# Where a prompt unit's output is turned, and where the first two score steps stand, in an attention trunk on eight cores

## The diff under test

Four things are done in the plan. A latent unit that a prompt unit follows has its transposes put one step later, ahead of a value product but behind the next two scores (list `early`). The copy out of PSUM (`o`) and the normalisation (`on`) become two steps, and a prompt unit's normalisation goes behind the next scores too. The first two score steps of phase 2 are put ahead of the last block's pooling and queries, which then take turns in the two remaining slots (`ring`); the score slots become 1 and 2. `begin2` waits only for the slots that hold no scores.

```diff
-S_SLOTS = (2, 3)
+S_SLOTS = (1, 2)
...
     def stage(k, adds=None, slot=False, **kw):
         if slot:
-            sl = rot[0] % 4
+            sl = ring[rot[0] % len(ring)]
...
         elif b + 1 < N_BLOCKS:
             last["g_sl"] = ((plan[-1]["sl"], plan[-1]["sn"] + 1),)
         else:
+            s_slots = (rot[0] % 4, (rot[0] + 1) % 4)
+            assert s_slots == S_SLOTS, s_slots
+            s_before = [n["s%d" % sl] for sl in s_slots]
+            scores(0)
+            scores(1)
+            ring[:] = [(rot[0] + 2) % 4, (rot[0] + 3) % 4]
+            rot[0] = 0
             pooled(b, u_sl, sb_sl)
         for p in range(3):
             stage("q", {"q": 1}, slot=True, p=p, qt_sl=spots("qt", 1), fold_sl=spots("foldq", 1), **B)
...
-    def tail(f):
-        for k, i, u, h, fin in later.pop(f, []):
-            stage(k, {"m": 1}, i=i, h=h, **u)
+    def tail(f, queue=later):
+        for k, i, u, h, fin in queue.pop(f, []):
+            stage(k, {} if k == "on" else {"m": 1}, i=i, h=h, **u)
...
     stage("begin2")
     stage("load2", **block(1))
-    s_before = [n["s%d" % sl] for sl in s_slots]
-    scores(0)
-    scores(1)
     n_ada = 0
     for f, (i, u, jk) in enumerate(flat):
         last = jk == u["steps"] - 1
         if f % 2 == 0:
             scores(f + 2)
             scores(f + 3)
+            tail(f, early)
         stage("pv", {"unit": 1} if last else {}, f=f, i=i, jk=jk, sl=s_slots[f % 2], sn=f // 2 + s_before[f % 2], end=last, **u)
         tail(f)
         if last:
             stage("o", {"o": 1}, i=i, **u)
-            gap = (2, 4, 5) if u["sample"] and u["b"] < 2 else (5, 7, 9)
+            split = u["sample"] and u["b"] < 2
+            gap = (3, 4, 5) if split else (5, 7, 9)
+            if u["sample"]:
+                stage("on", i=i, **u)
+            else:
+                early[f + 1].append(("on", i, u, 0, False))
             fin = u["hp"] == 1 or u["seq"] == 1
-            later.setdefault(f + gap[0], []).append(("ot", i, u, 0, False))
+            (early if split else later).setdefault(f + gap[0], []).append(("ot", i, u, 0, False))
...
                 elif k == "begin2":
                     for i in range(4):
-                        e.wait_ge(free[i], a["s%d" % i])
+                        if i not in S_SLOTS:
+                            e.wait_ge(free[i], a["s%d" % i])
...
                         ins = e.tensor_copy(out=Oc[:, o0:o0 + w, 0:129], in_=O_bank[o0 // 3][:, 0:w * 130].rearrange("p (a c) -> p a c", a=w)[:, :, 0:129])
                     ins.then_inc(free_o)
+                elif k == "on":
+                    na = 8
                     e.wait_ge(free_o, a["i"] + 1)
                     step(e.reciprocal(out=rl[:, 0:na], in_=Oc[:, 0:na, 128]))
```

## The program it belongs to

```python
q_lat, kv_lat, k_pe, gate_a, pool_in, gate_b = jnp.split(h @ w_in, SPLITS_AB, axis=-1)
q = (rmsnorm(q_lat, q_norm) @ w_uq).reshape(B, T, MLA_HEADS, QK_NOPE + QK_ROPE)
ckv = rmsnorm(kv_lat, kv_norm)
# latent tokens: keys are their own 4096 and 256 cached ones; prompt tokens: their own 256
s = einsum(q_nope, k_nope) + einsum(q_pe, k_pe)
p = softmax(s * sm_scale)
o_a = einsum(p, v)
o_b = multiscale_pool(pool_in, w_pool, pool_scale)
mixed = concatenate([o_a * silu(gate_a), o_b * silu(gate_b)])
x = x + gate * rmsnorm(mixed @ w_out)
...                                            # second layer: chunked gMLP
```

## The kernel as it stood

| | us |
|---|---|
| time, median of 3 runs | 1944.32 |
| lowest and highest run | 1866.19, 2038.14 |
| the profiled execution's own time | 1868.02 |
| its span | 1866.9 |
| TensorE busy in it | 1783.7 (96%) |
| ScalarE busy | 1008.3 (54%) |
| VectorE busy | 923.0 (49%) |

### Its profile

How to read it: one execution, slowest core, us unless ns; L and a number is a source line. 1 busy time by engine, 2 the same in 40 slices (tenths; PEclk the granted TensorE clock), 3 DMA queues, 4 the chain that set the end, 5 groups by cost and what they waited for, 6 DMA issues and landing times.

```text
span 1866.9 us, 34594 instructions; the slowest of 8 cores (1861.8 to 1866.9 us)
## 1 busy us (share of the span) xinstructions
PE 1783.7 (96%) x12645; PEld 922.9 (49%) x12645; DVE 923.0 (49%) x1490; ACT 1008.3 (54%) x1415; POOL 272.3 (15%) x460
## 2 busy tenths in 40 slices
PE   5789999999999999999999999999999999999997
PEld 1344545445555555555555554444444444444443
DVE  3355656522334333311111135777777767777775
ACT  1354555447777777777777765433424434334342
POOL 2211111100000200000000001312313213223130
PEclk9899999999999999999999999999999999999998
DMA  9969897441312983121010003113113022030111
GB/s 249 210 168 248 253 268 215 130 136 47 96 58 78 192 186 102 62 81 52 2 52 1 13 12 102 68 46 113 57 57 113 18 97 81 34 125 35 68 46 45
DMA packets 62841, 187.41 MB, mean 100 GB/s; under 512 B 9427, under 2 KB 20819, under 8 KB 58197
## 3 DMA queue, kind: packets, MB, share of 16 engines
q1 hardware_dynamic: 51462, 167.05, 27.8%
q0 software_dynamic: 9776, 18.04, 6.3%
q10 hardware_dynamic: 1440, 0.12, 0.1%
HBM read 153.62 MB, written 47.49 MB: 108 GB/s over the span
## 4 chain that ended last, share of the span: by engine, by line
PE 82%; DVE 6%; DMA 4%; issue 3%; POOL 3%; ACT 2%; SPq 1%; DVEq 0%; ACTq 0%; POOLq 0%
PE ps L789 40%; PE ps L957 14%; PE ps L971 13%; PE ps L954 8%; PE ps L861 3%; DMA sb_ada_f<-w_ada0s 1%; DVE sb_z L1486 1%; POOL sb_epsd L1496 1%; POOL sb_rstd L1498 1%; DMA sb_W_piT<-w_piT 1%; ACT sb_junk L1061 1%; PE ps L934 1%; DMA sb_x1b<-xs 1%; PE ps L1041 1%; DVE sb_h1T L1432 1%
## 5 line engine op out<-in xcount | busy, mean ns | idle before, releaser
L1136 ACT ACTIVATE sb_PT<-ps 128x1024 bf16<-128x1024 f32 x552 | 535.4, 1021 | 163.5 <-PE ps L954 163.4
L957 PE MATMUL ps<-sb_q,sb_ckvT 128*128 128x512 bf16 x1088 | 327.8, 383 | 3.2 <-DVE sb_qb L1344 2.0
L971 PEld LDWEIGHTS ps<-sb_ckv_aug,sb_PT 128*128 128x128 bf16 x4416 | 275.9, 98 | 76.6 <-issue 13.8
L971 PE MATMUL ps<-sb_ckv_aug,sb_PT 128*128 128x129 bf16 x4416 | 304.2, 220 | 4.4 <-DVE sb_Oc L1350 2.8
L789 PE MATMUL ps<-sb_h1T,sb_W_inc 128*128 128x512 bf16 x1280 | 282.8, 379 | 0.0
L1496 POOL TENSOR_SCALAR sb_epsd<-sb_ms 128x1 f32<-128x1 f32 (+1 forms) x150 | 66.4, 442 | 1091.7 <-ACT sb_junk L1061 1089.3
L1350 DVE COPY sb_Oc<-ps 128x387 f32<-128x387 f32 (+1 forms) x60 | 27.2, 510 | 368.6 <-PE ps L971 368.6
L789 PEld LDWEIGHTS ps<-sb_h1T,sb_W_inc 128*128 128x128 bf16 x1280 | 124.1, 98 | 143.9
L1061 ACT ACTIVATE sb_junk<-ps 128x1024 bf16<-128x1024 f32 (+2 forms) x160 | 106.9, 675 | 151.6 <-PE ps L789 111.5
L954 PE MATMUL ps<-sb_q,sb_kpeT 64*128 64x512 bf16 x1088 | 167.0, 383 | 0.0
L789 PE MATMUL ps<-sb_W_inc,sb_h1T 128*128 128x512 bf16 x640 | 141.9, 382 | 11.8 <-DVE sb_z L1486 8.6
(11 more groups left out here) (165 smaller groups left out, 1966.1 us busy)
## 6 DMA issues: line engine op xcount, KB each, us to landing
sb_ada_s<-w_ada SPq DMA_DIRECT2D x32, 512.0 KB, 5.1
sb_x<-xs SPq DMA_DIRECT2D x6, 2048.0 KB, 21.7
sb_xT<-xsT SPq DMA_DIRECT2D x6, 2048.0 KB, 14.4
sa_d<-sb_sa SPq DMA_DIRECT2D x8, 1024.0 KB, 23.0
sb_sa<-sa_d SPq DMA_DIRECT2D x8, 1024.0 KB, 8.8
sb_x3a<-xs SPq DMA_DIRECT2D x16, 512.0 KB, 5.9
sb_x3b<-xs SPq DMA_DIRECT2D x16, 512.0 KB, 6.1
ys<-sb_x3a SPq DMA_DIRECT2D x16, 512.0 KB, 3.4
```

The costliest lines, as they stand in the source:

```text
L957: ins = e.matmul(out, ckvT[:, j * 128:(j + 1) * 128], q_[:, h0 + h, p0:p0 + w], start=not rope_first, stop=rope_first)
L971: ins = e.matmul(O_acc(n0 + n_), P_[:, c:c + 128], ckv_aug[:, j, 0:129], start=new and (n0 + n_) % 3 == 0, stop=(a["end"] or not a["sample ...
L1136: e.activation(out=PT[:, a["f"] % 4], in_=SL[a["sl"]][:], func=AF.Exp, scale=SM_SCALE).then_inc(free[a["sl"]])
```

## Timing with the edit

The kernel needs nearly the same time, 0.33% less.

The changed kernel takes 1861.84 us (median of 17 runs) and the kernel before 1867.6 us (median of 17 runs); the ratio is 0.9967, 95% interval 0.996 to 0.9975, which is 6.2 us less (4.7 to 7.5). Some runs of either kernel take some per cent longer, with a lower clock on the cores of one die; two of the three runs that gave the 1944.32 us ahead are of that kind, and the ratios leave them out, which the plain medians do not. The profiled execution's time is 1862.44 us and its span 1861.4 us.

What follows compares the result with a forecast made beforehand. TensorE, busy 1783.7 us or 96% of the span, was taken to bound the kernel. From 1868 us, 5.6 us at the prompt units and 1.5 us at the border were taken off, giving 1861 us, range 1854 to 1868.

Steps and rivals of the forecast that it cites:

- Only TensorE's stops count: Where the change acts TensorE bounds the kernel, 96% of the span busy, so only places where it stops can gain.
- The prompt units, 4 x 1.4 us: At the four prompt units following a sample unit, nearly all of about 1.5 us idle each is won, 5.6 us.
- Its reading of the gap: Between last prompt product and next product, 448.27 to 452.89: 1.2 to 1.3 us scores, 0.61 us transposes, about 1.5 idle.
- The reason given, the order on VectorE: At prompt units, VectorE's 1.35 us of copies run ahead of the transposed copy and prompt's normalisation, under the scores.
- The border, 1.5 us between -2 and +4: Between the phases, early scores hide table load and first two exponentials; query copy and two-slot waits remain; balance 1.5 us.
- The way to the other side: Pooling and queries queue behind exponentials, matmuls at half speed, nothing won at prompts: about 1875 us; slower given 0.02.

## Looking back

### Why the prediction was right

The measured outcome is 1861.84 us against 1867.6 us, ratio 0.9967 (0.996 to 0.9975). Its main cause is that TensorE nearly stops waiting at the four prompt units, each of two steps, that follow a latent unit. The change made there alone shortened the way from the last gates of phase 1 to the last value product by 5.2 us in the median of the cores (708.0 to 702.8 us) and gave the ratio 0.9967 (0.9942 to 0.9992). The two early score steps at the border between the phases alone gave 2.1 us in the same measure; their ratio, 0.9981 (0.996 to 1.0002), is not clear of 1.

The forecast was 1861 us, from 1868 us less 5.6 us at the prompt units and 1.5 us at the border.

- Only TensorE's stops count. This held: its busy time is 1783.7 us before and 1784.8 us after, and the span is 5.5 us shorter (1866.9 to 1861.4 us).
- The prompt units, 4 x 1.4 us. Before, TensorE waited at them 3.0 us for the normalised output and 2.8 us for the copies out of PSUM. From the last prompt product to the next product it was 4.62 us and is 3.24 us, so 1.38 us each. Of the 5.8 us of waits 0.8 us is left, as each next product still waits 0.2 us for those copies. With the first score steps already early, the span of the value products falls from 695.3 us to 690.1 us, 5.2 us; the term was 0.4 us too large. Its reading of the gap was loose: the scores in it take 1.7 us and not 1.2 to 1.3, partly beside the transposes. The waits shown, 0.74 and 0.70 us, bear out the 1.4.
- The reason given, the order on VectorE. The forecast had the copies out of PSUM run ahead of the transposed copy and of the prompt's normalisation, under the scores. The trace of the kernel after shows this order at the first prompt unit: the copies at 448.31 us, the transposed copy at 449.72, the normalisation from 450.32. What it did not say is that two moves are needed, the transposes behind the next scores and the prompt's normalisation behind them too. With the prompt's normalisation put back right behind its copies, and a second buffer so that this could be done, the 3.0 us and most of the 2.8 us still went, but the value-weight matmuls waited 6.0 us for the transposed copy, which now stood behind the normalisation; the ratio was 1.0 (0.9979 to 1.0021). With the transposes put back ahead of the scores and the normalisation left late, all 5.8 us of waits came back.
- The border, 1.5 us between -2 and +4, the early scores hiding the first exponentials and the last block's steps waiting for two slots in place of four. The first exponentials and their table load of 1.28 us left the path (the wait of 1.2 us is gone), the last query copy is still waited for (2.0 us before, 1.6 us now), and the two slots brought the foreseen wait for a pooling copy, 1.5 us. Where the clock stays at its full level the balance of this is 0.4 us (20.84 to 20.47 us from the gates to the fifth pair of products). The median, with the cores whose clock falls, moved by 2 us (22.43 to 20.48 us), since the fall shows on five cores before and on three after. The forecast counted the slow clock only against the change, so that its 1.5 us lies near the measured 2 us is in part luck.
- The way to the other side, pooling and queries queued behind the exponentials with matmuls at half speed. On the profiled core its mechanism was there: eight query matmuls took 3.40 us, where eight took 1.89 us before. But it replaced a slow stretch of the kernel before, from about 399.8 to 406.6 us, and was the shorter of the two.

The forecast has no term for what comes behind the last value product, and there 1.5 us were lost again (765.3 to 766.9 us in the median of the cores), so of 7.3 us 5.8 us reach the end; the times say 6.2 us (4.7 to 7.5). The loss goes with the granted clock. Over the six kernels profiled, cores that spend 7 us at the lower level there need 764.0 us, those with 12 to 13 us 765.1 to 765.7, those with 19.5 to 19.7 us 766.5 to 767.2, and the others, with 10.4 or with 15.6 to 16.4 us, 765.5 to 767.1. Whether the change brings about the longer slow time, or these executions happened to have it, no run shows.

### What to carry to other kernels

Where one engine sets the time, list its waits one by one with their counts; at the prompt units the part of them that the reorder could cover was a good forecast, 5.6 us for 5.2 measured. Work put behind something else must be followed through the helper engine's own queue: putting the transposes behind the scores paid only because the prompt's normalisation was put behind their copy as well. With either move alone the value products took 696.4 and 695.3 us from first to last, against 690.1 us with both and 695.3 us with neither. And a gain inside a kernel has to be followed to its end: here 1.5 of 7.3 us were lost again behind the last value product.

### What the runs showed of the hardware that was not expected

At the border TensorE's granted clock fell on some cores and not on others in the same execution. Each line below is a stretch of the profiled core: its start and end and its length in us; the busy time, with the number of instructions, of TensorE, its weight loads, VectorE, ScalarE and GpSimd; the granted clock as a share of full speed; the DMA engines' busy share and GB/s. In the kernel before:

```profile
396.00:399.40 3.40, 1.08 (x6) 0.36 (x6) 2.66 (x4) 1.28 (x2) 0.00 (x0) 1.00 0.00 0
399.40:402.50 3.10, 2.60 (x8) 0.35 (x8) 0.00 (x0) 1.80 (x2) 0.00 (x0) 0.56 0.63 182
402.50:406.00 3.50, 2.85 (x9) 0.65 (x10) 0.00 (x0) 2.34 (x3) 0.00 (x0) 0.50 0.74 105
406.00:407.20 1.20, 1.20 (x18) 1.20 (x17) 0.00 (x0) 1.11 (x2) 0.62 (x1) 0.75 0.90 191
407.20:412.00 4.80, 4.80 (x51) 2.74 (x49) 0.00 (x0) 3.38 (x5) 0.00 (x0) 1.00 0.79 162
```

and in the kernel after, on its profiled core:

```profile
392.00:393.80 1.80, 1.80 (x11) 0.56 (x10) 0.00 (x0) 1.04 (x2) 0.00 (x0) 1.00 0.00 0
393.80:397.80 4.00, 2.21 (x22) 1.27 (x20) 2.73 (x4) 3.34 (x4) 0.00 (x0) 1.00 0.00 0
397.80:401.30 3.50, 3.40 (x8) 0.96 (x8) 0.00 (x0) 1.91 (x2) 0.00 (x0) 0.53 0.00 0
401.30:402.80 1.50, 0.00 (x0) 0.00 (x0) 1.22 (x1) 0.00 (x0) 0.00 (x0) 0.96 0.00 0
402.80:408.00 5.20, 5.15 (x49) 2.91 (x50) 0.00 (x0) 3.61 (x4) 0.00 (x0) 1.00 0.50 151
```

Before, TensorE was busy 1.08 of 3.40 us and then the clock stood at its lower level, 1.2 GHz (0.50), from about 399.8 to about 406.6 us, through the first score steps and products. After, it was busy 2.21 of 4.00 us ahead of the fall, and the lower level fell on the queries. A core with the fall needs 22.43 to 22.84 us from the end of the last gates to the fifth pair of value products before, against 20.84 to 20.87 us without; after, it is 21.59 to 21.84 against 20.47 to 20.48. With the first scores behind the queries the fall shows on 10 of 16 cores (the kernel before and the prompt units alone), with the early scores on 9 of 32 (the whole change, the border alone, and the two in which one of the two moves at the prompt units was put back); these are one execution each. The Trainium skill, TensorE: Matmul & The Clock Gate, Part 1, names 1.2 and 2.4 GHz as the two levels of the clock gate, and says that the slow stretch at a kernel's start differs from run to run. The 0.50 and 1.00 agree, and the values between are stretches that hold both; here the difference shows in the middle of a kernel, between cores of one execution.

The page ScalarE: Activation LUTs of the Trainium skill (What ACT_TABLE_LOAD costs) gives about 1283 ns for a table load and about 1380 ns for a drain beside it. The load agrees, 1.28 us before and after. Of a drain nothing shows in the kernel after, ScalarE alone:

```profile
392.74 1.02 ACT L1137 ACTIVATE sb_sb<-ps 128x1024 f32<-128x1024 f32 x1 [2.43 <-PE ps L798]
...
393.78 1.28 ACT L1146 ACT_TABLE_LOAD   x1
...
395.08 1.94 ACT L1146 ACTIVATE sb_PT<-ps 128x1024 bf16<-128x1024 f32 x2
```

The load starts 0.02 us after the gate's activation ends, and the exponential 0.02 us after the load.
